# Sums of squares of the queries: four column positions of a bank of their own, copied and transposed, in place of one-column products

**Profile.** The page is one execution under the profiler, slowest core; times in us unless marked ns, Lnnn a source line. Parts: engine busy times, 40 slices in busy tenths (PEclk is TensorE's granted clock), DMA queues, the critical chain, the costliest instruction groups (busy, mean ns, idle before and its releaser), DMA issues.

```text
span 1179.1 us, 14172 instructions
## 1 busy us (share of the span) xinstructions
PE 1144.7 (97%) x5841; PEld 982.2 (83%) x5841; DVE 540.9 (46%) x1065; ACT 251.3 (21%) x470; POOL 24.9 (2%) x87
## 2 busy tenths in 40 slices
PE   6999999999999999999999999999999999999997
PEld 4788878888888878888888888888788888888886
DVE  2455635555655547452555565555823231111113
ACT  3322323000000244653300000025423330000001
POOL 1000330000000000000000000000000000000000
PEclk9999999999999999999999999999999999999999
DMA  9999708878868462270887786844431335354430
GB/s 349 289 331 353 250 3 307 315 270 291 303 224 303 133 72 87 92 250 1 306 311 276 267 309 217 313 142 149 131 114 37 125 115 203 112 178 143 144 106 36
DMA packets 154576, 234.55 MB, mean 199 GB/s; under 512 B 8801, under 2 KB 126609, under 8 KB 154513
## 3 DMA queue, kind: packets, MB, share of 16 engines
q1 hardware_dynamic: 154156, 233.54, 58.8%
q10 hardware_dynamic: 357, 0.12, 0.0%
HBM read 232.19 MB, written 1.44 MB: 198 GB/s over the span
## 4 chain that ended last, share of the span: by engine, by line
PE 90%; DVE 5%; ACT 2%; SPq 1%; issue 1%; DMA 1%; DVEq 0%
PE PS L668 47%; PE PS L737 19%; PE PS L691 7%; PE PS L681 4%; PE PS L844 2%; PE PS L1091 1%; DMA ada_slot<-in_ada_w 1%; DVE ada_acc L1577 1%; PE PS L596 1%; SPq L376 1%; PE PS L1165 1%; SPq L367 1%; PE PS L877 1%; DVE work L1874 1%; PE PS L860 1%
## 5 line engine op out<-in xcount | busy, mean ns | idle before, releaser
L668 PE MATMUL PS<-hT,slot 128*128 128x256 f32 x2672 | 591.2, 380 | 3.0 <-ACT hT L1273 1.7
L668 PEld LDWEIGHTS PS<-hT,slot 128*128 128x128 f32 x2672 | 507.3, 190 | 74.0 <-issue 5.5
L737 PE MATMUL PS<-act,slot 128*128 128x256 f32 x1056 | 239.2, 380 | 1.5 <-DVE act L1704 1.5
L737 PEld LDWEIGHTS PS<-act,slot 128*128 128x128 f32 x1056 | 200.1, 190 | 30.9 <-DVE act L1704 2.3
L1675 DVE TENSOR_SCALAR ffn_work<-PS,pcol 128x256 f32<-128x256 f32 x100 | 50.7, 541 | 314.5 <-PE PS L668 314.4
L1308 ACT ACTIVATE ffn_work<-ffn_work 128x256 f32<-128x256 f32 x66 | 27.5, 417 | 611.9 <-DVE ffn_work L1685 611.9
L1577 DVE SCALAR_TENSOR_TENSOR ada_acc<-ada_slot,cond,ada_acc 128x1024 f32<-128x1024 f32 x119 | 152.5, 1281 | 6.2 <-DMA ada_slot<-in_ada_w 1.5
L691 PE MATMUL PS<-oT,slot 128*128 128x256 f32 x384 | 85.1, 381 | 0.3 <-DVE att_work L1899 0.3
L691 PEld LDWEIGHTS PS<-oT,slot 128*128 128x128 f32 x384 | 72.2, 190 | 11.3 <-issue 1.8
L681 PE MATMUL PS<-xg,slot 128*128 128x257 f32 (+1 forms) x256 | 58.5, 382 | 2.4 <-DVE xT L1639 2.4
L681 PEld LDWEIGHTS PS<-xg,slot 128*128 128x128 f32 (+1 forms) x256 | 47.3, 187 | 12.3 <-issue 5.2
(11 more groups left out here) (277 smaller groups left out, 773.7 us busy)
## 6 DMA issues: line engine op xcount, KB each, us to landing
ada_slot<-in_ada_w SPq DMA_DIRECT2D x144, 512.0 KB, 8.0
slot<-in_ffn_w_up SPq DMA_DIRECT2D x44, 1024.0 KB, 11.3
slot<-in_ffn_w_down SPq DMA_DIRECT2D x22, 1024.0 KB, 5.0
slot<-in_w_up SPq DMA_DIRECT2D x22, 1024.0 KB, 5.1
slot<-in_sb_w_in SPq DMA_DIRECT2D x12, 1024.0 KB, 13.3
slot<-in_w_in SPq DMA_DIRECT2D x11, 1024.0 KB, 5.3
slot<-in_w_down SPq DMA_DIRECT2D x11, 1024.0 KB, 4.9
slot<-in_dsa_w_in SPq DMA_DIRECT2D x10, 1024.0 KB, 5.2
```

The costliest lines, as they stand in the source:

```text
L668: last = mm(PS[:, bank, half * T:half * T + T], slot[s][:, k, m * P:(m + 1) * P], x[:, k, :], start=k == 0, stop=k == KC - 1)
L737: last = mm(PS[:, c // 2, (c % 2) * T:(c % 2) * T + T], w[:, j_odd * D + c * P:j_odd * D + (c + 1) * P], act[:, j_odd, :], start=start and ...
```

**Old kernel.**

| what | value |
|---|---|
| time, median of three runs | 1179.6 us |
| the profiled execution's own time | 1180.95 us |
| its span | 1179.1 us |
| PE busy | 1144.7 us (97%) |
| DVE busy | 540.9 us (46%) |
| ACT busy | 251.3 us (21%) |
| mean granted TensorE clock | 0.994 of full speed |
| first and last `qrs` root (L1415) start | 457.3 and 531.0 us |

**Task.**

```python
def rms_norm(x, g):
    xf = x.astype(jnp.float32)
    y = xf * lax.rsqrt(jnp.mean(xf * xf, axis=-1, keepdims=True) + RMS_EPS)
    return (y * g.astype(jnp.float32)).astype(x.dtype)

def dsa_attention(h, w_in, q_gain, k_gain, w_uv, w_out, rel_bias):
    ...
    q = rms_norm(q.reshape(B, S, DSA_HEADS, DSA_LATENT), q_gain).astype(jnp.float32)
    k = rms_norm(lat, k_gain).astype(jnp.float32)
    ...
        logits = jnp.einsum('bqhd,bqkd->bqhk', qb, kg) * scale
        logits = logits + jnp.swapaxes(bias, -1, -2).astype(jnp.float32)
        logits = jnp.where(valid[:, :, None, :], logits, NEG)
        p = jax.nn.softmax(logits, axis=-1)
        return jnp.einsum('bqhk,bqkd->bqhd', p, vg)
```

**Patch.** The two one-column products of each head leave `scores`. Each pair's four sums (two heads, two halves of the tokens) are formed by four products with 32 columns of ones as weights and 128 tokens moving, each on its own 32 output partitions, in bank 3. ScalarE copies the 128x128 result to SBUF, TensorE transposes it back into bank 3, and ScalarE takes the root of one column in 32. All of this is issued a pair ahead of the scores that need it, behind new semaphores.

```diff
+        q_sum = part_sum[:, 0:P]
...
                 for e in range(2):
-                    for tt in range(2):
-                        mm(PS[:, 4 + e, 384 + tt:385 + tt], sq[:, 2 * b + e, tt * P:(tt + 1) * P], ones[:, 0:1],
-                           start=tt == 0, stop=True, skip_group_check=True)
-                    mm(PS[:, 4 + e, 0:P], qh[:, b, e, 0:P], kn[:, 0:P], start=False, stop=True, skip_group_check=True)
+                    mm(PS[:, 4 + e, 0:P], qh[:, b, e, 0:P], kn[:, 0:P], start=True, stop=True, skip_group_check=True)
...
+            def query_sums(p, ago=0):
+                b = p % 2
+                was_read(0, ago)
+                if p:
+                    pe.wait_ge(qrs_ready, p)
+                for e in range(2):
+                    for tt in range(2):
+                        at = 32 * (2 * e + tt)
+                        last = mm(PS[at:at + 32, 3, 0:P], ones[:, 0:32], sq[:, 2 * b + e, tt * P:(tt + 1) * P],
+                                  start=True, stop=True, skip_group_check=True)
+                last.then_inc(qsum_full, 1)
+
+            def turn_sums(p):
+                pe.wait_ge(qsum_ready, p + 1)
+                pe.transpose(PS[:, 3, P:2 * P], q_sum, ident[:, :]).then_inc(qturn_full, 1)
...
             project_q(0)
             project_q(1)
+            query_sums(0, 1)
             pe.wait_ge(kn_ready, 1)
             scores(0)
+            turn_sums(0)
+            query_sums(1)
             for p in range(H // 2):
+                if p < 7:
+                    turn_sums(p + 1)
                 if p < 6:
                     project_q(p + 2)
...
                 turn(p, frees=1 if p == 5 else None)
                 if p < 7:
                     scores(p + 1)
+                if p < 6:
+                    query_sums(p + 2)
                 mix(p)
...
+            def take_sums(p):
+                act_e.wait_ge(qsum_full, p + 1)
+                act_e.activation(q_sum, PS[:, 3, 0:P], ACT.Copy).then_inc(qsum_ready, 1)
+
+            def query_roots(p):
+                b = p % 2
+                act_e.wait_ge(qturn_full, p + 1)
+                act_e.activation(qrs[:, b, :, :].rearrange("p e t -> p (e t)").unsqueeze(2),
+                                 PS[:, 3, P:2 * P].rearrange("p (n j) -> p n j", j=32)[:, :, 0:1], ACT.Sqrt,
+                                 bias=eps_col[:, :]).then_inc(qrs_ready, 1)
+
             def softmax(p):
                 b = p % 2
-                full(2)
-                act_e.activation(qrs[:, b, :, :], PS[:, 4:6, 384:386], ACT.Sqrt, bias=eps_col[:, :]).then_inc(qrs_ready, 1)
+                skip(2)
...
             read_q(0)
             read_q(1)
+            take_sums(0)
+            query_roots(0)
+            take_sums(1)
             softmax(0)
             for p in range(H // 2):
+                if p < 7:
+                    query_roots(p + 1)
                 if p < 6:
                     read_q(p + 2)
                 read_p(p)
+                if p < 6:
+                    take_sums(p + 2)
                 if p < 7:
                     softmax(p + 1)
```

More of the change, by code:

```diff
@@ L253, in build @@
         logits_ready = sem("logits_ready")
+        qsum_full = sem("qsum_full")
+        qsum_ready = sem("qsum_ready")
+        qturn_full = sem("qturn_full")
         qrs_ready = sem("qrs_ready")
```

**Predicted.** The prediction took TensorE to bound the stretch: -1.3 us of its own work, +1.9 at the start, -0.3 in the first pair and -1.0 before the sixth pair's transposition gave -0.7 us, so 1178.9 us; range 1176.8 to 1181.4 us.

**After the run.** About level: a run takes 0.35% less time than it did.

| what | before | after |
|---|---|---|
| median of 11 runs each | 1179.6 us | 1177.38 us |
| lowest and highest | 1179.0, 1184.77 | 1175.35, 1178.28 |
| ratio after to before | | 0.9965, 95% interval 0.9954 to 0.9976 |
| the profiled execution's own time | 1180.95 us | 1177.58 us |
| its span | 1179.1 us | 1175.6 us |

The ratio stands for a gain of about 4.1 us (0.0035 of 1179.6), with 2.8 and 5.4 us at the ends of its interval. The medians lie only 2.2 us apart, the means 3.8 us (1180.7 and 1176.9 us), because the runs of either kernel scatter by several us, and unevenly.

A forecast was written before the change was run, and what follows sets the result against it.

The forecast's parts named there:

- the term for TensorE's own work: TensorE's stream over eight pairs: 5.8 us removed, 4.5 us added, net minus 1.3 us.
- the one-column products hold TensorE 0.72 us a pair, 5.8 us in all: In the scores: two one-column products a head hold TensorE 0.36 us, so removing them saves 5.8 us over eight pairs.
- the new sums, the transposition and the semaphore waits add 0.56 us a pair: Added TensorE work each pair: sums 0.3 us, transposition 0.11 us, semaphore waits 0.15 us; 4.5 us in all.
- the sum: Whole kernel: -1.3 + 1.9 - 0.3 - 1.0 = -0.7 us, giving 1178.9 us.
- the start loses 1.9 us: Before the loop: TensorE waits for the first root before the second pair's sums; projection moves from 456.93 to near 458.8 us.
- about 1.0 us of the wait before the sixth pair's transposition goes: At 527.88 us: of 1.39 us, about 1.0 goes; chain starts 0.6 us sooner, TensorE has 0.4 us more work.
- The 0.26 us in the first pair: First pair, where TensorE waits briefly for VectorE: about 0.3 us of the start's loss returns.
- in the steady state the copy hides behind the value mix, and the root in ScalarE's wait for the projection: Steady-state pairs: the copy of the sums and the root are both hidden behind other work or waiting.
- The way to the other side: Transposition waits about 0.4 us for ScalarE's copy in each of six pairs, giving 1181.3 us; no separate chance stated.

**Why the prediction missed the size.**

The time fell by about 4.1 us by the ratio of the runs (0.9965, interval 0.9954 to 0.9976), and the span of the profiled execution by 3.5 us; 0.7 us was forecast. The median, 1177.38 us, lay inside the range of 1176.8 to 1181.4 us, and that was partly luck: 1179.6 us times the ratio is 1175.5 us, below the range. The mechanism was forecast in its parts, but the term for TensorE's own work was mis-sized: it was put at 1.3 us less over the eight pairs, and 3.58 us went.

**The main cause.** TensorE bounds this attention, and the change takes work from its stream in every pair: from one transposition of probabilities to the next there are 10.29 us instead of 10.77. The stretch that the change touches, from the first product of sums or scores to the last value mix, is 3.73 us shorter: TensorE's own work (the stretch without those waits for VectorE, and for ScalarE at the start, that the trace marks) fell by 3.58 us and its waits for VectorE by 1.58 us (1.94 to 0.36), and 1.43 us of waits for ScalarE came at the start. Variants of the kernel split it another way. Taking the sums a pair ahead with the root off the way from scores to logits, in the old one-column form, shortened it by 2.89 us. The new form (four column positions, copy, transposition) with no wait at the start shortened it by 2.33 us more (82.56 to 80.23). The order of the start that the change has, with its waits, costs 1.49 us of that again (80.23 to 81.72). -2.89 - 2.33 + 1.49 = -3.73 us.

**Step: the one-column products hold TensorE 0.72 us a pair, 5.8 us in all. Too small.** They held it 0.90 us a pair, 7.2 us over eight. This is the largest miss, 1.4 us. The prediction read from the first of them to the start of the next product, 0.36 us a head. But the product behind them was slowed too: it took 0.31 us to its successor (486.87 to 487.18), and 0.22 us once no one-column product stood before it (488.81 to 489.03). In a kernel with the products doubled the pair grew by 0.89 us; in one with a pair's sums in a row, their eight instructions take 0.88 us. A one-column instruction thus costs 0.11 us, about as much as one with 128 columns moving (the six transpositions of probabilities take 0.66 us). In the Trainium skill, TensorE: Matmul & The Clock Gate, section LDWEIGHTS (loading the stationary operand), the time of a weight load goes by the columns of the weights, about P / 1.2 ns, which for 128 columns is an estimate of 107 ns. The trace agrees with that figure: one-column instructions with 128 columns of weights follow each other every 0.11 us. That the weight load is what sets this distance is not shown, as no run gave a one-column product fewer columns of weights.

**Step: the new sums, the transposition and the semaphore waits add 0.56 us a pair. Too large.** They add 0.42 us, 1.1 us less over eight pairs: 0.36 for the sums, 0.16 for the transposition, less 0.10 us by which the stretch from the projection to the next transposition is shorter. The sums and the transposition were put too low together (0.41 against 0.52 us); the 0.15 us for semaphores was an allowance with no row behind it, and no wait is marked there.

**Step: the sum. Counted twice.** The prediction charged eight pairs of added and removed work, and then +1.9 us for the start, which already held the first pair's net (-0.16 us by its own numbers) and the second pair's sums and transposition (+0.56 us). That is 0.4 us too much. Together: TensorE's own work, waits left out, is 3.58 us less (83.51 to 79.93 us), where the prediction has 1.3 us. The two steps above would make it 3.8 us; the start of the loop takes part of that back, as TensorE's own work there grew by 0.43 us (2.20 us before, 4.06 us with 1.43 us of waits after).

**Step: the start loses 1.9 us. Right.** From the first sums or scores to the first projection of the loop it went from 2.20 to 4.06 us, +1.86. Of this 1.43 us are waits, for the root behind its table load (1.04 us) and for the copy (0.39 us). With the second pair's sums moved into the first projection 1.49 us came back.

**Step: about 1.0 us of the wait before the sixth pair's transposition goes. Right.** 1.39 us became 0.36, for the two reasons that were given: VectorE begins on the logits 0.60 us sooner after the last scores, and TensorE has 0.42 us more to do beside it. The 0.26 us in the first pair, forecast as 0.3, went as well. Another wait, 0.29 us in the last pair, was not named and went too.

**Step: in the steady state the copy hides behind the value mix, and the root in ScalarE's wait for the projection. Right.** In the trace of the changed kernel no wait of TensorE for either is marked between 464 and 522 us. The way to the other side, 0.4 us of waiting in each of six pairs, did not come.

One thing the prediction did not say matters more than its terms: the two gains need each other. With the one-column products simply left out and the root where it was, TensorE's own time fell by 6.6 us, but the stretch only by 4.20 us, because its waits for VectorE rose from 1.94 to 4.33 us. In that kernel and in the one before, the softmax does not start when the scores end: the root starts 3.30 us after the transposition of probabilities in both, behind ScalarE's copies and a table load of 1.28 us, although the scores end 0.9 us sooner in one of them. With the root a pair ahead, VectorE begins on the logits 2.38 us after that transposition instead of 3.88 us. The change removes less work, and keeps all of it, since the softmax starts sooner.

**What to carry to other kernels.**

Price a tiny product by the distance between two starts that lie well before and well behind it, less what the products between them take where no tiny one stands before them: part of its cost shows in its neighbour. Here the one-column products of a head and the product behind them took 0.67 us (486.51 to 487.18), of which that product needs 0.22 us by itself. Where an engine that bounds the time gives up work, look at what it must wait for next; a step taken out of the other engines' chain at the same time keeps the gain. What starts that chain is a thing to read and not to assume; here it was ScalarE's own queue of copies and a table load. If the start of a loop is charged on its own, leave its turns out of the per-turn sum.

**What the runs showed of the hardware.**

A float32 one-column product with 128x128 weights (two instructions) costs TensorE 0.22 us, as much as a float32 product of 128 tokens. Four products with 32 columns of weights and 128 tokens, on four column positions, cost 0.36 us together (eight instructions in 490.21 to 490.57 us), so 0.09 us each. Where the clock was at its lower level, a float32 product of 128 columns came every 0.43 us (906.69 to 907.11 us in the kernel before); at the full clock the same product of the changed kernel came every 0.22 us (904.37 to 904.59 us).

Each pair still pays two table loads on ScalarE, of 1.28 us each, for the root and for the exponentials. In the kernel before, the load began at 487.86 us, right behind a copy that began at 487.02 us and took 0.82 us, and 0.4 us before the last product of the scores began (488.28 us), whose end the root had to wait for: the load itself waited for nothing but its turn on ScalarE. Here the root started 0.02 us after its load had ended (457.96 + 1.28 to 459.26). The Trainium skill, ScalarE: Activation LUTs, section What ACT_TABLE_LOAD costs, has 1283 ns for the load, which the trace shows as well, and about 1380 ns for a drain with each switch. Of that drain no row here shows anything.
